# Causal masks of eight attention heads moved from TensorE products into a fused VectorE instruction, with a new order of the two maps in long rows

### What is the reference?

```python
# differential head
s1 = einsum('qd,kd->qk', q1_block, k1);  s2 = einsum('qd,kd->qk', q2_block, k2)
a1 = softmax(where(mask, s1, -inf));     a2 = softmax(where(mask, s2, -inf))
out = (a1 - lam * a2) @ v
# forgetting head
sc = einsum('qd,kd->qk', q_block, k) * scale + c[q] - c[k]
out = softmax(where(mask, sc, -inf)) @ v
```

### Which lines change?

The mask leaves TensorE. q is scaled by a negative factor, so `s_ps` now holds the negated scores; where a query must not look, VectorE adds +1e30 with a row of 1024 columns (`mask_row`: zeros, and the mask in the last 128), of which each row of scores takes the last n. One fused instruction does the addition in place and takes the minimum of the result, which is the bias that the exponential wants; ScalarE then computes exp(-s + bias). The fused instruction is built as two: the main one and a read of the accumulator.

In differential heads, rows of over 512 keys (i+1 from 4 on, `SHORT_ROWS`) have map 1 first: TensorE scores it first, VectorE and ScalarE take it first. Its exponentials go by turns to `second_row` (even i) and to `prob[:, 1]` (odd i), so ScalarE needn't wait until the transposes of the block before have read them. ScalarE now has both exponentials of block i+1 ahead of the copies of block i's transposes; before, map 1's stood behind them.

The rest makes room: `gl_r` goes (layer 1 uses `q2_rest` in its place), `ident_r`, `mask_r` and `negones_r` go and `ones_r` comes, and the scratch of the software DMA is halved. No other DMA is touched.

```diff
@@ tables and memory
-MASKED = -1.0e30
+MASKED = 1.0e30
+HUGE = 3.0e38
+SHORT_ROWS = 4
+        second_row = ctx.enter_context(nc.sbuf_tensor("second_row", [P, SEQ], F32))
-        ident_r = sb("ident_r", [P, P], F32R)
-        mask_r = sb("mask_r", [P, P], F32R)
-        negones_r = sb("negones_r", [P, P], F32R)
-        gl_r = sb("gl_r", [P, SEQ], F32R)
+        mask_row = sb("mask_row", [P, SEQ])
+        ones_r = sb("ones_r", [P, P], F32R)
-                return hd.times(2 * NQT) + (2 * i + mp)
+                return hd.times(2 * NQT) + (2 * i + maps_of(i).index(mp))
-        def row_place(i, n):
-            first = HALF * (i % 2) if i < 4 else 0
-            return slice(first, first + n)
+        def diff_row(i, mp, n):
+            if i < SHORT_ROWS:
+                return prob[:, mp, HALF * (i % 2):HALF * (i % 2) + n]
+            return second_row[:, 0:n] if mp and i % 2 == 0 else prob[:, mp, 0:n]
+        def maps_of(i):
+            return (0, 1) if i < SHORT_ROWS else (1, 0)
@@ TensorE, scores
-                            nc.tensor.matmul(out, negones_r[:], cm[:, c0:c1], start=False,
-                                             stop=False, skip_group_check=True)
-                    nc.tensor.matmul(s_ps[:, bank_pair, i * P:keys], ident_r[:], mask_r[:], start=False,
-                                     stop=True, skip_group_check=True).then_inc(scores_ready, 1)
+                            last = nc.tensor.matmul(out, ones_r[:], cm[:, c0:c1], start=False,
+                                                    stop=True, skip_group_check=True)
+                    last.then_inc(scores_ready, 1)
@@ TensorE, attention
-                    for mp in range(2):
-                        if i + 1 < NQT and mp < maps:
+                    for n in range(2):
+                        if i + 1 < NQT and n < maps:
+                            mp = maps_of(i + 1)[n] if diff else 0
...
@@ ScalarE, exps
-                    A(prob[:, pair, row_place(i, n) if diff else slice(0, n)], s_ps[:, pair, 0:n], ACT.Exp, bias=colc[:, NEG + c:NEG + c + 1],
+                    A(diff_row(i, mp, n) if diff else prob[:, pair, 0:n], s_ps[:, pair, 0:n], ACT.Exp, scale=-1.0, bias=colc[:, NEG + c:NEG + c + 1],
@@ ScalarE, attention
+                        long = i + 1 >= SHORT_ROWS
+                        if long:
+                            exps(i + 1, 1)
                         if i > 0:
-                            act.wait_ge(w_ready, hd.times(NQT).at(i if i < 3 else i + 1))
+                            act.wait_ge(w_ready, hd.times(NQT).at(i + 1 if long else i))
                         exps(i + 1, 0)
-                        if i < 3:
+                        if not long:
                             exps(i + 1, 1)
...
-                    if 3 <= i < NQT - 1 and diff:
-                        exps(i + 1, 1)
@@ VectorE, negmax
-                    V.tensor_reduce(colc[:, c:c + 1], s_ps[:, mp if diff else i % 2, 0:n], AX, ALU.max,
-                                    negate=True).then_inc(negmax_ready, 1)
+                    row = s_ps[:, mp if diff else i % 2, 0:n]
+                    V.tensor_tensor_reduce(row, row, mask_row[:, SEQ - n:SEQ], 1.0, HUGE, ALU.add, ALU.min,
+                                           colc[:, c:c + 1]).then_inc(negmax_ready, 1)
@@ VectorE, attention
-                        negmax(i + 1, 0)
+                        negmax(i + 1, maps_of(i + 1)[0] if diff else 0)
...
-                            negmax(i + 1, 1)
+                            negmax(i + 1, maps_of(i + 1)[1])
@@ start, VectorE and GpSimd
-            V.memset(colc[:, QS:QS + DIFF_HEADS], 64 ** -0.5).then_inc(o_evacuated, 1)
-            V.memset(colc[:, QS + DIFF_HEADS:QS + HEADS], 128 ** -0.5)
+            V.memset(colc[:, QS:QS + DIFF_HEADS], -(64 ** -0.5)).then_inc(o_evacuated, 1)
+            V.memset(colc[:, QS + DIFF_HEADS:QS + HEADS], -(128 ** -0.5))
-            steps.link(nc.gpsimd.memset(mask_f, 0.0))
+            steps.link(nc.gpsimd.memset(mask_row[:], 0.0))
@@ launch
-    nc = bacc.Bacc("TRN2", target_bir_lowering=False, num_devices=1, dynamic_dma_scratch_size=8192)
+    nc = bacc.Bacc("TRN2", target_bir_lowering=False, num_devices=1, dynamic_dma_scratch_size=4096)
```

More of the change, by code:

```diff
@@ L934, in transposes @@
                             pe.wait_ge(tr_lo, hd.times(GROUPS_HEAD).at(done - GROUPS[i - 1] + 1))
-                        row = prob[:, 1, row_place(i, (i + 1) * P)] if diff else prob[:, i % 2]
+                        row = diff_row(i, 1, (i + 1) * P) if diff else prob[:, i % 2]
                         for j in range(4 * g, min(4 * g + 4, i + 1)):
@@ L981, in attention @@
                             scores(i + 1, mp)
-                        fill(4 * i + mp + 2)
+                        fill(4 * i + n + 2)
                     if i >= 2 and i % 2 == 0:
@@ L999, in gk_sums @@
                 for half in range(2):
-                    last = nc.tensor.matmul(out[:, half_cols(half)], wgk_h[:], gl_r[:, half_cols(half)],
+                    last = nc.tensor.matmul(out[:, half_cols(half)], wgk_h[:], q2_rest[:, half_cols(half)],
                                             start=True, stop=True)
@@ L1264, in _ @@
                                                    pattern=[[-1, DIFF_HEADS]], channel_multiplier=1))
-            steps.link(nc.gpsimd.memset(mask_f, 0.0))
-            nc.gpsimd.affine_select(out=mask_f, in_=mask_f, compare_op=ALU.is_ge, fill=MASKED,
+            steps.link(nc.gpsimd.memset(mask_row[:], 0.0))
+            diagonal = mask_row[:, SEQ - P:SEQ]
+            nc.gpsimd.affine_select(out=diagonal, in_=diagonal, compare_op=ALU.is_ge, fill=MASKED,
                                     base=0, pattern=[[-1, P]], channel_multiplier=1).then_inc(gp_const, 1)
@@ L1567, in attention @@
                         act.wait_ge(coef_ready, hd.times(2 * NQT).at(2 * i + 1))
-                        row = prob[:, 0, row_place(i, n)]
+                        row = diff_row(i, 0, n)
                         A(row, row, ACT.Copy, scale=colc[:, c:c + 1]).then_inc(scaled_ready, 1)
@@ L2199, in coefficients @@
                     c = 2 * (i % 2)
-                    dve.wait_ge(exp_ready, task(hd, i, 1, True).at(1))
+                    dve.wait_ge(exp_ready, hd.times(2 * NQT).at(2 * i + 2))
                     V.reciprocal(colc[:, RL + c:RL + c + 2], colc[:, L + c:L + c + 2]).then_inc(coef_ready, 1)
@@ L2222, in attention @@
                         dve.wait_ge(scaled_ready, hd.times(NQT).at(i + 1))
[L2223 to L2225 removed]
+                        row = diff_row(i, 1, n)
+                        V.scalar_tensor_tensor(row, row, colc[:, C2 + c + 1:C2 + c + 2],
+                                               diff_row(i, 0, n), ALU.mult, ALU.add).then_inc(w_ready, 1)
                         if i + 1 < NQT:
[L2227 removed]
+                            negmax(i + 1, maps_of(i + 1)[1])
                         if i < 3:
@@ L2878, in _ @@
             dve.wait_ge(unit_free, 2 * st["mix"] + 2)
-            steps.link(V.tensor_copy(gl_r[:], gl_t[:]))
-            V.tensor_tensor(gl_r[P // 2:P], gl_t[P // 2:P], gl_r[P // 2:P], ALU.subtract)
+            steps.link(V.tensor_copy(q2_rest[:], gl_t[:]))
+            V.tensor_tensor(q2_rest[P // 2:P], gl_t[P // 2:P], q2_rest[P // 2:P], ALU.subtract)
             V.tensor_copy(wgk_h[:], wgk_r[:, 0:DK]).then_inc(gk_w, 1)
```

10 lines of the change are left out of this document (4 added, 6 removed).

### What does the profiler show before the change?

The page is one execution under the profiler, slowest core; times in us unless marked ns, Lnnn a source line. Parts: engine busy times, 40 slices in busy tenths (PEclk is TensorE's granted clock), DMA queues, the critical chain, the costliest instruction groups (busy, mean ns, idle before and its releaser), DMA issues.

```text
span 2550.2 us, 32462 instructions
## 1 busy us (share of the span) xinstructions
PE 2504.0 (98%) x11924; PEld 2075.8 (81%) x11924; DVE 1863.2 (73%) x2578; ACT 1157.3 (45%) x1880; POOL 754.3 (30%) x566
## 2 busy tenths in 40 slices
PE   9999999899999999999999999999999999999998
PEld 8888888787888878887778888888788887888887
DVE  7777555658766689988675668685866668999866
ACT  6566433535443444444642334353544445444364
POOL 2000000023332256666420000002423325666542
PEclk9999999999999999999999999999999999999999
DMA  4001000123333443332231011113343344333222
GB/s 147 26 26 34 25 26 26 50 83 136 124 104 120 151 143 103 100 129 70 73 109 42 26 34 33 34 42 103 116 140 108 103 144 143 127 103 100 82 66 83
DMA packets 84736, 218.89 MB, mean 86 GB/s; under 512 B 9344, under 2 KB 11408, under 8 KB 84592
## 3 DMA queue, kind: packets, MB, share of 16 engines
q1 hardware_dynamic: 81600, 206.87, 24.5%
q0 software_dynamic: 2272, 7.77, 0.8%
q10 hardware_dynamic: 720, 2.36, 0.2%
HBM read 168.20 MB, written 48.76 MB: 85 GB/s over the span
## 4 chain that ended last, share of the span: by engine, by line
PE 81%; DVE 12%; ACT 3%; issue 2%; DMA 1%; POOL 0%; SPq 0%; DVEq 0%; ACTq 0%; POOLq 0%
PE gemm_ps L825 12%; PE gemm_ps L827 12%; PE gemm_ps L826 12%; PE s_ps L825 8%; PE s_ps L827 8%; PE s_ps L826 8%; PE to_ps L827 5%; PE to_ps L826 5%; PE to_ps L825 5%; PE s_ps L1027 1%; DVE wlo L2507 1%; PE to_ps L937 1%; DVE wlo L2084 1%; DVE b_blocks_lo L2608 1%; DMA hid_raw<-hidden 1%
## 5 line engine op out<-in xcount | busy, mean ns | idle before, releaser
L825 PE MATMUL gemm_ps<-a_hi,whi 128*128 128x512 f32 x992 | 408.5, 412 | 5.5 <-DVE a_lo L2148 3.5
L827 PE MATMUL gemm_ps<-a_hi,wlo 128*128 128x512 f32 x992 | 389.0, 392 | 0.0
L826 PE MATMUL gemm_ps<-a_lo,whi 128*128 128x512 f32 x992 | 388.0, 391 | 0.0
L825 PEld LDWEIGHTS gemm_ps<-a_hi,whi 128*128 128x128 f32 x992 | 187.5, 189 | 41.1 <-DVE a_lo L2148 5.1
L827 PEld LDWEIGHTS gemm_ps<-a_hi,wlo 128*128 128x128 f32 x992 | 186.7, 188 | 41.4
L826 PEld LDWEIGHTS gemm_ps<-a_lo,whi 128*128 128x128 f32 x992 | 187.6, 189 | 31.5 <-issue 1.0
L1730 ACT ACTIVATE whi<-wraw_a 128x512 fp32r<-128x512 f32 (+1 forms) x204 | 122.8, 604 | 175.0 <-PE s_ps L827 135.8
L2507 DVE TENSOR_TENSOR wlo<-wraw,whi 128x512 fp32r<-128x512 f32 (+1 forms) x204 | 180.8, 887 | 28.4 <-ACT whi L1730 27.9
L1358 POOL TENSOR_TENSOR hid_raw<-hid_raw 128x512 f32<-128x512 f32 x104 | 173.5, 1678 | 80.9 <-DMA hid_raw<-hidden 35.1
L2507 DVE TENSOR_TENSOR wlo<-wraw_a,whi 128x512 fp32r<-128x512 f32 (+1 forms) x204 | 175.0, 858 | 27.9 <-ACT whi L1730 26.4
L825 PE MATMUL s_ps<-a_blocks,whi 128*128 128x512 f32 x448 | 176.7, 394 | 4.4 <-issue 3.0
(11 more groups left out here) (415 smaller groups left out, 6432.6 us busy)
## 6 DMA issues: line engine op xcount, KB each, us to landing
wraw<-panels SPq DMA_DIRECT2D x89, 512.0 KB, 3.6
wraw<-folds SPq DMA_DIRECT2D x60, 512.0 KB, 4.4
wraw_a<-folds SPq DMA_DIRECT2D x60, 512.0 KB, 4.4
hid_raw<-hidden SPq DMA_DIRECT2D x116, 256.0 KB, 3.8
hidden<-sumsq SPq DMA_DIRECT2D x64, 256.0 KB, 2.9
hidden<-zs SPq DMA_DIRECT2D x32, 256.0 KB, 2.1
hidden<-zt SPq DMA_DIRECT2D x32, 256.0 KB, 2.0
h<-x_t SPq DMA_DIRECT2D x12, 512.0 KB, 5.4
```

Of the source, the lines that this page charges most:

```text
L825: nc.tensor.matmul(out, hi_w, hi_x, start=start, stop=False, skip_group_check=True)
L826: nc.tensor.matmul(out, hi_w, lo_x, start=False, stop=False, skip_group_check=True)
L827: return nc.tensor.matmul(out, lo_w, hi_x, start=False, stop=stop, skip_group_check=True)
```

### How fast was the old version?

| | before |
|---|---|
| median of 3 runs | 2549.97 us (2549.4 to 2553.57) |
| the profiled execution's own time | 2551.85 us |
| its span, first to last instruction | 2550.2 us |
| TensorE busy | 2504.0 us, 98% |
| VectorE busy | 1863.2 us, 73% |
| ScalarE busy | 1157.3 us, 45% |
| attention of layer 0 | about 56 to 500 us of the span |
| granted TensorE clock, mean | 0.996 |

### What did the forecast say?

Seven heads were taken as bound by TensorE, the last by the chain through three engines. Differential heads +9.8 and forgetting heads -1.9 gave +7.9 on 2551.85, 2559.8; the median being 1.9 lower, 2558 us, with 8 in 10 for 2543 to 2567.

### What happened to the run time?

New time over old: 1.0031, so close to no change.

| | before | changed |
|---|---|---|
| median of 14 runs each | 2550.09 us (2547.89 to 2554.53) | 2558.65 us (2556.36 to 2561.15) |
| ratio | | 1.0031, 95% interval 1.0025 to 1.0038 |
| the profiled execution's own time | 2551.85 us | 2556.95 us |

A forecast was written before the change was run, and what follows sets the result against it.

The forecast's parts named there:

- Masks, 0.12 us each: On TensorE, dropping 96 mask products saves 0.12 us each, at most 11.5 us if TensorE never waits.
- e, 0.10 us: Delay the fused instruction adds to each row of scores on VectorE: 0.10 us, between bounds of 0 and 0.20.
- Short rows, +0.8: Differential head, rows up to 512 keys: eight fused instructions on the path make block 3's transposes 0.8 us late.
- Block 4's weights +0.5, its second group +0.6, block 5's +0.95: Differential head: block 4's weights 0.5 us later, second transpose groups of blocks 4 and 5 0.6 and 0.95 us late.
- Masks in blocks 5 and 6, -0.15 and -0.25: Differential head: masks dropped from the scores of blocks 5 and 6 win back 0.15 and 0.25 us.
- Forgetting heads, -0.6 each: First three forgetting heads: six masks at 0.12 less 0.1 save 0.6 us a head, 1.9 us for three.
- Last head and start, 0: Last head: each block loses a mask (-0.12) and gets e (+0.10), total 0; start-phase changes also counted as nothing.
- The sum: Whole kernel: +9.8 us from four differential heads and -1.9 from three forgetting heads, +7.9 us.
- A: Rival: nothing waits and the masks are won, giving 2538.5 us, or 2543 with the short rows' share lost; chance 0.20.
- the four steps: Fused instruction, exponential, `pt_hi` and `pt_lo` between the weights' end and the second transpose group; 3.7 us in block 5.
- B: Rival: the reorder costs what the masks give, so no change, 2550 to 2552 us; chance 0.14.
- C: Rival: VectorE's fused instruction runs at half rate, its main part taking 1.22 us more at 1024 keys; 2593 us; chance 0.08.

The follow-up runs named there:

- no mask at all: The kernel before without its mask products in all eight heads and nothing in their place, so no causal mask; 2547.05 us, ratio 0.9985.
- the copy first: The changed kernel with map 0's exponential, in rows over 512 keys, behind the copy of transpose group 0 instead of ahead; 2551.28 us, ratio 1.0.

### Why was the prediction right?

**Masks, 0.12 us each:** right as a price (nearly seven of the eight came through in a forgetting head, -0.8), and right that most are eaten in the differential heads.

**e, 0.10 us:** the mis-sized term; 0.06 by the rows of 512 keys. The main instruction is as long as the reduction (1230 ns for 1221), as taken. It was the read that was over-sized: 141 ns by its row, not the 196 taken from ScalarE's, and more than half of it overlaps (0.08 us with the main instruction's end).

**Short rows, +0.8:** the table has 0.38, and 0.41 with the fused instruction alone. Eight rows at 0.06 would give 0.48.

**Block 4's weights +0.5, its second group +0.6, block 5's +0.95:** +0.41, +0.65 and +0.96. The path was right too: the prediction named VectorE's instruction on map 0's row as what comes between the weights and the copy. Each step is shown by the order alone (+0.43, +0.58, +1.05) and taken back by the copy's place.

**Masks in blocks 5 and 6, -0.15 and -0.25:** -0.11 and -0.19. The sum of a differential head was to be 2.45 and is 2.0; the 0.4 between them is the short rows' term. The prediction gave 1.15 for a head at e = 0 and 2.45 at 0.10; on the line between them, 0.06 gives 1.9.

**Forgetting heads, -0.6 each:** -0.8. e is smaller and, but for block 0, hidden, as said; removing the masks for nothing gave -0.8 too.

**Last head and start, 0:** the last head's length differs by 1.4 us between the two traces of the kernel before, with the granted clock at 0.78 and 1.00 in the same window (below); that is more than eight masks at 0.12 us, or eight reads at 0.06. The start gave 0.1 to 0.4 us (59.4 and 59.5 for 59.8 and 59.6), about what two traces of one kernel differ by.

**The sum**, +7.9, is +5.3 to +5.7 in the traces up to the last head: four heads at 2.0 for 2.45, and 0.8 for 0.6 in the three others. With e at 0.06 the prediction's own sum would have been about 4 x 1.9 - 3 x 0.7 = +5.5 (an estimate), and its time 2555 to 2556 us. The medians have +8.6 and +6.0, and the first one's interval, 6.4 to 9.7 us, leaves the attention's 5.3 to 5.7 out. So it was luck that 2558 met the median of 2558.65 so closely: e was too large by about as much as the medians show beyond the attention, and that part was in no term.

**The rivals.** A (nothing waits) fell at the point it named: the weights still end just as their transposes start (149.12 and 149.18), so the four steps do not fit between them and the second group. B (the reorder costs what the masks give) is true of the whole fused instruction in the differential heads but not of the order, whose cost nothing covers. C (half rate), which no trace had shown, fell at the first row: 1230 ns for 1221. That is with one source in PSUM and one in SBUF; no run here tried the fused instruction with two in SBUF.

### What carries over to other kernels?

When two long instructions on one engine change places, ask what short one stands behind them and who waits for it: here a 0.6 us copy stood behind an exponential that now had to wait for a VectorE instruction queued behind the weights, and that cost TensorE 2 us a head, while everything that was to be saved, 16 products of 0.12 us, was partly covered already. (Taking map 0's row ahead of the weights on VectorE, as before, was not tried within the new order.) An instruction saved on the busiest engine counted here only where no wait followed it before the end of the stretch (0.8 us of a forgetting head's 8 x 0.12, 0.4 of a differential head's 16 x 0.12); take it out for nothing once (as "no mask at all" does) before paying for it on another engine. Apply such a change by the kind of stage: fused in the forgetting heads alone it gave the largest gain by the medians, 0.17 and 0.18%, in both of its runs.

### What did the runs show of the hardware that was not expected?

Two executions of one and the same kernel part ways at TensorE's clock. In the last head of the kernel before, TensorE idles 2.76 us for the weights in both traces, then does the same instructions. Windows of the first trace (the column behind POOL's is the granted clock):

```profile
460.00:465.00 5.00, 2.72 (x9) 1.75 (x10) 3.63 (x10) 3.79 (x9) 0.00 (x0) 0.88 0.00 0
465.00:470.00 5.00, 5.00 (x22) 3.57 (x21) 2.28 (x6) 3.33 (x8) 0.00 (x0) 0.78 0.02 5
```

and of the second:

```profile
460.00:465.00 5.00, 2.97 (x13) 1.97 (x14) 3.88 (x10) 3.71 (x9) 0.00 (x0) 1.00 0.00 0
465.00:470.00 5.00, 5.00 (x32) 4.38 (x31) 3.51 (x9) 4.82 (x10) 0.00 (x0) 1.00 0.02 5
```

TensorE's timeline, first trace:

```profile
462.28 0.33 PE L937 MATMUL to_ps<-ident,prob 128*128 128x128 f32 x1 [2.76 <-DVE prob L2194]
...
463.22 3.13 PE L989 MATMUL s_ps<-v_t,ones 128*128 128x512 f32 x4
```

and second:

```profile
462.03 0.33 PE L937 MATMUL to_ps<-ident,prob 128*128 128x128 f32 x1 [2.76 <-DVE prob L2194]
...
462.96 1.93 PE L989 MATMUL s_ps<-v_t,ones 128*128 128x512 f32 x4
```

Behind the same idle time the granted clock fell in one execution (means of 0.88 and 0.78 in the two windows; four products in 3.13 us) and stayed at 1.00 in the other (1.93 us). With what follows, the second trace's last head is 1.4 us shorter, more than the 0.8 us that a forgetting head's masks are worth. Three other runs have the same four products behind a wait of 2.89 us: they take 1.88 us with the forgetting heads alone fused, 2.53 with the fused instruction alone, and 3.62 with the copy first, where the granted clock from 460 to 465 us is 0.50.

Up to the last head the granted clock is 1.00 in both traces of the kernel before (59.7 to 458.6 us) and in those of the change and of the order alone (59.5 to 455 us), where TensorE has waits of up to 0.9 us. Behind the last head the same happens again: the first trace has 0.66 from 500 to 505 us, behind a wait of 1.98 us, and the second, behind the same wait, stays at 1.00. Near 2125 us both traces fall (0.66 from 2125 to 2130 in the first; 0.79 and 0.87 in the two windows from 2120 to 2130 in the second). Why the clock falls in one execution and not in the other stays open.
